# Two-layer encoder, second attention: query pieces copied first in their steps, head outputs scaled one step later

## The diff under test

On ScalarE the copy of a query piece (pieces 0 and 2, steps 2 and 6) goes to the front of its step, ahead of the exponential; on VectorE the operations that take the same piece go to the front of their step, ahead of the lo copies and the row maximum. The key and value pieces stay where they are. The multiplication of the outputs by the inverse sums goes on VectorE from steps 0 and 4 to steps 1 and 5, and the two ScalarE copies that follow it each go one step on.

```diff
--- before.py
+++ after.py
@@ -1173,6 +1173,8 @@
                 proj = not (last and h0 % 2)
                 g0 = G_HEADS1 + 2 * (h0 + 1)
                 for s in range(NQ):
+                    if s in (2, 6) and proj:
+                        copy_piece(1 - p, h + 1, s // 2 - 1, PA[0])
                     if s + 1 < NQ:
                         exp1(h, s + 1)
                     elif proj:
@@ -1184,15 +1186,15 @@
                         p_hi(h, p, s, 1)
                     if s == 0 and not is_first(h):
                         copy_piece(p, h, 3, PA[0])
-                    if s in (2, 4, 6) and proj:
+                    if s in (4,) and proj:
                         copy_piece(1 - p, h + 1, s // 2 - 1, PA[0])
-                    if s == 1 and not is_first(h):
+                    if s == 2 and not is_first(h):
                         out_bottom1(h - 1, 1)
-                    if s == 2 and not is_first(h):
+                    if s == 3 and not is_first(h):
                         out_hi1(h - 1, 1)
-                    if s == 5:
+                    if s == 6:
                         out_bottom1(h, 0)
-                    if s == 6:
+                    if s == 7:
                         out_hi1(h, 0)
                     if is_first(h) and s == 0:
                         split_uq(g0, 2 * i, h + 1, a1["pj_ready"], 4 * h + 3)
@@ -1793,6 +1795,8 @@
                 h, p = h0 + 2 * i, h0 % 2
                 proj = not (last and h0 % 2)
                 for s in range(NQ):
+                    if s in (2, 6) and proj:
+                        lo_piece(1 - p, h + 1, s // 2 - 1, PA[0])
                     if s == 1:
                         v_lo(h, p)
                     p_lo(h, p, s, 0)
@@ -1804,13 +1808,13 @@
                         p_lo(h, p, s, 1)
                     if s == 0 and not is_first(h):
                         lo_piece(p, h, 3, PA[0])
-                    if s in (2, 4, 6) and proj:
+                    if s in (4,) and proj:
                         lo_piece(1 - p, h + 1, s // 2 - 1, PA[0])
                     if s in (3, 7):
                         inverses1(h, s // 4)
-                    if s == 0 and not is_first(h):
+                    if s == 1 and not is_first(h):
                         scale_out(h - 1, 1)
-                    if s == 4:
+                    if s == 5:
                         scale_out(h, 0)
                     if not proj and s == 0:
                         split_lo(G_WO1, 0, KT)
```

## The program it belongs to

```python
def mla_attention(u, pos, w_down, q_norm_w, w_uq, kv_norm_w, w_ukv, w_o):
    down = u @ w_down
    c_q = _rms_norm(down[..., :512], q_norm_w)
    c_kv = _rms_norm(down[..., 512:768], kv_norm_w)
    k_rope = _rope(down[..., 768:][:, :, None, :], pos)[:, :, 0]
    q = (c_q @ w_uq).reshape(B, S, 16, 64 + 32)
    q_nope, q_rope = q[..., :64], _rope(q[..., 64:], pos)
    kv = (c_kv @ w_ukv).reshape(B, S, 16, 64 + 64)
    k_nope, v = kv[..., :64], kv[..., 64:]
    for qb in range(8):                      # 128 queries at a time
        s = (einsum(q_nope, k_nope) + einsum(q_rope, k_rope)) * 96 ** -0.5
        p = masked_softmax(s)                # keys up to the end of the query's 64-frame chunk
        outs.append(einsum(p, v))
    return concatenate(outs) @ w_o
```

## The kernel as it stood

| what | value |
|---|---|
| time, median of 3 | 2897.53 us (2884.75 to 2898.49) |
| profiled execution | 2894.89 us, span of its trace 2893.2 us |
| busy share of the span | TensorE 92%, VectorE 54%, ScalarE 40%, GpSimd 15% |
| mean granted TensorE clock | 0.97 of full speed |
| stretch 1700 to 1750 us, inside the second attention, busy us of 50 | TensorE 44.42, VectorE 30.72, ScalarE 31.74, GpSimd 23.50 |

### Its profile

How to read it: one execution, slowest core, us unless ns; L and a number is a source line. 1 busy time by engine, 2 the same in 40 slices (tenths; PEclk the granted TensorE clock), 3 DMA queues, 4 the chain that set the end, 5 groups by cost and what they waited for, 6 DMA issues and landing times. The chain is left out here.

```text
span 2893.2 us, 36975 instructions
## 1 busy us (share of the span) xinstructions
PE 2656.9 (92%) x12454; PEld 2180.8 (75%) x12454; DVE 1558.0 (54%) x2547; ACT 1165.2 (40%) x2067; POOL 421.1 (15%) x430
## 2 busy tenths in 40 slices
PE   3899999879999999999998888888799999999997
PEld 2677777758788888887866777777577888888886
DVE  4477777757754443443765666666376323232346
ACT  2366656634521203123454666666246122131224
POOL 0000000000100010051042544444110000000000
PEclk8999999979999999999998999999899999999999
DMA  8233333363343241421342111111632211111123
GB/s 319 76 88 106 103 99 99 87 235 90 102 131 101 67 144 44 123 73 58 94 132 68 35 29 25 34 29 35 225 95 85 61 51 51 43 51 51 44 88 102
DMA packets 327070, 258.35 MB, mean 89 GB/s; under 512 B 40711, under 2 KB 290870, under 8 KB 325950
## 3 DMA queue, kind: packets, MB, share of 16 engines
q1 hardware_dynamic: 311150, 198.40, 23.5%
q0 software_dynamic: 14736, 50.34, 5.7%
q10 hardware_dynamic: 1088, 8.39, 0.7%
HBM read 216.17 MB, written 33.59 MB: 86 GB/s over the span
## 5 line engine op out<-in xcount | busy, mean ns | idle before, releaser
L1871 PE MATMUL PA<-U,W 128*128 128x512 f32 x3804 | 944.9, 403 | 61.8 <-DVE H L1758 40.8
L1871 PEld LDWEIGHTS PA<-U,W 128*128 128x128 f32 x3804 | 721.6, 192 | 231.2 <-DVE H L1758 37.3
L783 ACT ACTIVATE W<-raw 128x1024 fp32r<-128x1024 f32 (+2 forms) x262 | 260.0, 994 | 814.7 <-PE PA L1871 387.3
L1871 PE MATMUL SC<-U,W 128*128 128x512 f32 x2082 | 486.3, 392 | 9.1 <-DVE W L1249 5.0
L1871 PEld LDWEIGHTS SC<-U,W 128*128 128x128 f32 x2082 | 390.4, 188 | 96.8 <-DVE W L1249 6.7
L1871 PE MATMUL PA<-H,W 128*128 128x512 f32 x1554 | 363.8, 392 | 5.3 <-DVE W L1249 3.2
L1871 PE MATMUL SC<-H,W 128*128 128x512 f32 x1536 | 355.3, 390 | 0.0
L1871 PEld LDWEIGHTS PA<-H,W 128*128 128x128 f32 x1554 | 291.7, 189 | 67.5 <-DVE W L1249 3.6
L1249 DVE TENSOR_TENSOR W<-raw,W 128x1024 fp32r<-128x1024 f32 x232 | 285.0, 1229 | 95.9 <-ACT W L783 94.6
L1871 PEld LDWEIGHTS SC<-H,W 128*128 128x128 f32 x1536 | 288.1, 188 | 60.6 <-issue 1.0
L596 POOL DMA_DIRECT2D ada<-in_ada_w x80 | 57.9, 724 | 880.4 <-DVE acc L1263 877.4
(11 more groups left out here) (251 smaller groups left out, 3090.1 us busy)
## 6 DMA issues: line engine op xcount, KB each, us to landing
raw<-in_ffn_w SPq DMA_DIRECT2D x160, 512.0 KB, 4.0
ada<-in_ada_w POOLq DMA_DIRECT2D x80, 512.0 KB, 4.6
U<-attention_out SPq DMA_DIRECT2D x4, 3584.0 KB, 17.3
raw<-in_da_w_qkv SPq DMA_DIRECT2D x24, 512.0 KB, 5.3
ada_first<-in_ada_w ACTq DMA_DIRECT2D x4, 2048.0 KB, 17.9
H<-H SPq DMA_DIRECT2D x32, 256.0 KB, 5.3
attention_out<-ostage SPq DMA_DIRECT2D x32, 256.0 KB, 2.9
raw<-in_da_w_o SPq DMA_DIRECT2D x16, 512.0 KB, 4.0
```

Of the source, the lines that this page charges most:

```text
L783: nc.scalar.activation(W[:, slot, 0, 0:kt * P], raw[:, slot, 0:kt * P], ACT.Copy).then_inc(w_hi, 1)
L1871: ins = mm(bank, W[:, slot, a, kt * P:(kt + 1) * P], moving(b, kt)[:, cols], start=kt == first and (a, b) == SPLIT[0], stop=kt == last and ...
```

## Expected

TensorE was taken to bound the second attention, with a softmax chain nearly as long. Waits removed, at most about 40 us, were given back: about 0.6 us a head over 15 heads, 9 us slower, 2906 us, range 2876 to 2934.

## On the chip

New time over old: 1.0075, so slower.

The changed kernel takes 2914.89 us (median) against 2890.36 for the kernel before: a ratio of 1.0075, 95% interval 1.0061 to 1.0089, or about 22 us slower. One of the five executions of the changed kernel ran at a granted clock of 0.65 and took 3848.21 us; the ratio is taken without it. The profiled execution has a span of 2909.2 us, and its busy times are those of before to within 3 us on every engine.

The account below looks back on a forecast made before the run.

Parts of the forecast that it names:

- the wait for the piece: TensorE ahead of key projections, twice a head: waits of 1.13 and 1.57 us, about 40 us at most removable.
- waits for lo copies: Step 7: a longer wait ahead of the transposes replaces 1.13 us; step 4: a later lo copy delays the transposed inverses.
- the maximum would be put off: VectorE, step 2: the row maximum of block 4 waits 1.9 us behind the query piece.
- scaling the outputs later: VectorE, outputs scaled a step later: falls into idle time and moves nothing.
- loss of 0.45 us in step 7: TensorE's projection of step 7 begins at about 1711.95 against 1711.48, after a longer wait ahead of the transposes of block 7.
- The exponential of that step: ScalarE, block 7 in step 6: begins at about 1707.4 behind the copy instead of 1705.37, given as 2.1 us later.
- The term that was mis-sized: TensorE, step 4: transposed inverses come at about 1732.65 against 1732.47, giving the gain back, less 0.2 us.
- the gain: TensorE, step 3: the projection begins some 1.5 us earlier than 1727.60.
- A rival on ScalarE: Exponential behind a copy awaiting a projection: each query piece alone costs +0.7 us a head, 11 us; no chance given.

## Review

### Why the prediction was right in direction and too small

The forecast was 2906 us, 9 us over the 2897.53 us then known; the change took the kernel from 2890.36 to 2914.89 us, about 22 us. A head of the attention goes in eight steps, each for a block of 128 queries. TensorE projects a piece of the next head in every odd step; the query pieces, projected in steps 1 and 5, are taken out of their one bank in steps 2 and 6.

- **Main cause.** In step 2 VectorE now does its three operations on the first query piece ahead of the row maximum of block 4, which starts the longer chain of work. A head of the second attention is 1.46 us longer at full clock (29.85 to 31.31 us), which over 15 heads is 21.9 us, the measured 0.75%. With the first query piece alone taken first, a head was 1.27 us longer and the kernel 0.52% slower; with the second alone 0.18 us and 0.09% (interval 0.9997 to 1.0022, so no difference in the time); with the outputs alone 0.00 us and no difference. The parts make up the whole: 1.27 + 0.18 = 1.45. With the row maximum of block 4 put ahead of the piece on VectorE, and nothing else undone, 0.82 of the 1.46 us came back.

- **How it comes about.** TensorE, ahead of the projection of step 3, waited 1.57 us for VectorE's three operations on the query piece. Taking them first lets that projection begin 1.41 us sooner. But the row maximum of block 4, whose scores are there at about the same time, then begins 1.90 us later. Behind it hang the exponential of block 4 and the lo copy of block 3 (with which VectorE frees the bank of its transposes), then the maximum of block 5 (1.27 us later), its exponential and the lo copy of block 4; and for that lo copy TensorE waits ahead of the inverse row sums of step 4, which begin 1.28 us later. Before the change the two paths were nearly even: TensorE already waited 0.29 us for that lo copy. So this chain had no room, and what stays of the delay is added to the head: 1.27 of the 1.90 us, as the piece no longer stands between the two maxima.

- **What the forecast had right.** It said slower, with a range (2876 to 2934 us) that holds the time, though it gave its largest chance, 0.43, to the same time. It said that the wait for the piece would go, that waits for lo copies would take its place in steps 4 and 7, that the maximum would be put off by 1.9 us (1.90), and that scaling the outputs later would move nothing (it moved 0.00 us a head).

- **Where it came near by luck.** Its 2906 us lie 9 us from the measured time although its loss is less than half of the measured one, because the 2897.53 us it started from are 7 us more than the kernel before took beside the changed one. Its loss of 0.45 us in step 7 was 0.28 at the projection and 0.18 in the length of a head, but by two errors that nearly cancel: it put the transposes of step 7 at 7.14 us after the projection of step 5, behind two lo copies, with 0.9 us of work behind them; they came at 6.34, behind one lo copy, with 1.51 us behind them. The exponential of that step came 1.99 us later, where the forecast says 2.1 and its own times give 2.0.

- **The term that was mis-sized.** It let the inverses of step 4 come only 0.2 us later than before; they come 1.28 us later. It placed them in the changed kernel 12.34 us behind the projection of step 1, and they came at 12.27. What was wrong is the figure for the kernel before: 12.16 us, read in a head whose projection of step 3 ran at half the clock for most of its length. Its six matmuls took 2.53 us there and 1.66 at full clock, and the granted clock was 0.52 between 1728 and 1730 us. At full clock the inverses before come at 10.99 us. So the baseline came from a head in which TensorE itself was 1.17 us late; of the fifteen heads of that execution four have this projection slowed and eleven do not. It made the gain look as if it were just given back, where it is given back nearly twice (2.69 us for 1.41).

- **The clock is not the cause.** Heads that the clock slowed occur in all six kernels. In the fourteen lengths of each profiled execution they add 10.8 us before and 13.2 after, 2.4 us of difference, beside 20.4 us (14 x 1.46) from the order of work. Both sums are from one execution, but the mean granted clock of whole executions agrees: 0.972 in the four executions of the changed kernel that the ratio rests on, and 0.972 in 25 of the kernel before.

- **A rival on ScalarE.** The copy put ahead of the exponential waits for TensorE's projection and holds the exponential back: in step 2 that of block 3 began 2.03 us later. But the transposes of block 3 on TensorE, which need it, began only 0.30 us later (4.34 us after the projection of step 1, against 4.04), and with the maximum put back in front the exponential of block 4 came 0.14 us later than before. So ScalarE's order is not what costs most in step 2. It may have a share in the 0.46 us left there, and in the 0.18 us of step 6 it has one: its hi copy behind the exponential began 1.14 us later, VectorE's lo copy of the same tile 1.59 us. Those shares were not taken apart.

The Trainium skill, "PSUM — Partial Sum Buffer", section "Engine vs sequencer instructions", says that the queues of ScalarE and VectorE are strictly first in, first out. The trace agrees: with the piece ahead of it in program order the maximum of block 4 began 1.90 us later, and with the two exchanged it began 4.26 us after the projection of step 1, against 4.28 before the change.

### What to carry to other kernels

A wait of the bounding engine is worth what the next wait behind it leaves: before an operation is moved to the front of an in-order queue, look at what stands behind it there, and follow that chain to the next place where the bounding engine waits. Here a wait of 0.29 us, two steps on, was the sign that the second path had no room. Take the baseline of such a sum from a stretch at full clock, and from several periods: the lengths of all heads, side by side, show at once which one is not typical.

### What the runs showed of the hardware

The granted clock of TensorE fell to half (0.50 and 0.52 in windows of 2 us, that is 1.2 of 2.4 GHz) for parts of some heads and not of others, though their work and their waits are the same: one head of the kernel before took 29.83 us at a granted clock of 1.00, another 32.30 at 0.92. The fall came after pauses of TensorE (1.13 and 1.57 us in that head), but the same pauses stand in heads in which it did not fall: of fifteen projections in step 3, each behind a pause of 1.56 to 1.66 us, four took 2.44 to 2.53 us for their six matmuls and eleven 1.62 to 1.66. The Trainium skill, "TensorE: Matmul & The Clock Gate", section "What's actually happening", names half and full rate, 1.2 and 2.4 GHz, as the two states; the short windows here, at 0.50 and 1.00, agree.
